# A block of convolution, expert routing and gating on 8 cores: no drain between the first and the convolution stage, other orders of the work in three loops

## The edit

1. First to second stage: the barrier is gone. The diagonals get their own memory over the `x` tiles, and VectorE builds the first two before the last two pooling blocks.
2. Convolution: the groups of a pair run in a new order, the statistics of the even block come one group before the pair's last, and the layer norm of that block is placed before the last evacuation. ScalarE goes block by block.
3. Router: the transposes stay behind the output products; the product comes after the gates of the next channel block.
4. The casts of expert 0's weights go from GpSimd to ScalarE. The bit search moves two of the four small operations ahead of the count. The loads of `Wco`, `Wpool` and `Wout` are issued after the fourth token tile. The final stage's transposes stand between the two halves of the gate product.

```diff
+    ORDER = ((0, 0), (0, 1), (1, 0), (1, 1), (2, 0), (3, 0), (2, 1), (3, 1))
+    DG_FREE = (2, 4, 7, 8)
 # placement
+    sd = Bump(nc, base, 143 * K + 4 * UW * 4, 206 * K)
+    dg = [sd.take("dg%d" % i, [128, 31, 128], BF16) for i in range(2)]
 # TensorE, convolution
-            barrier(e, 3 * s + 1)
+            e.wait_ge(sem["v"], 16 * (s + 1))
...
-                e.wait_ge(sem["cb"], 8 * (B // 2 + 1))
+                e.wait_ge(sem["cb"], 8 * (B // 2) + (6 if b % 2 == 0 else 8))
...
-                for i in range(4):
+                for pos, (i, bb) in enumerate(ORDER):
...
-                    if p == 1 and i == 0:
-                        statistics(0)
+                    if pos == 6:
+                        statistics(2 * p)
+                    if p == 1 and pos == 1:
                         statistics(1)
-            statistics(2)
             statistics(3)
 # TensorE, router
                         out_products(n)
                         if n > 16 * s:
-                            router(n - 1)
+                            router_transposes(n - 1)
+                    m = 4 * (b - 1) + j // 2
+                    if m >= 2 and j % 2 == 0:
+                        router_product(16 * s + m - 2)
 # VectorE, first stage and convolution
+                if b == 3:
+                    e.wait_ge(sem["tr"], 16 * (s + 1))
+                    e.wait_ge(sem["sw"], 16 * 3)
+                    build_dg(8 * s)
+                    build_dg(8 * s + 1)
                 if b >= 1:
                     pool_block(b - 1)
             pool_block(3)
-            barrier(e, 3 * s + 1)
...
+                evacuate(p, 0)
+                evacuate(p, 1)
+                build_dg(q + 2)
+                evacuate(p, 2)
+                evacuate(p, 3)
+                build_dg(q + 3)
+                evacuate(p, 4)
+                evacuate(p, 5)
+                evacuate(p, 6)
+                if p == 0:
+                    build_dg(q + 4)
                 layer_norm(2 * p)
+                evacuate(p, 7)
+                if p == 0:
+                    build_dg(q + 5)
                 layer_norm(2 * p + 1)
 # VectorE, bit search
+            rstep(e.scalar_tensor_tensor(out=tmp2[:], in0=half[bit % 2][:], scalar=-0.5 if bit < 23 else -1.0, in1=cand[:], op0=ALU.mult, op1=ALU.add))
+            rstep(e.tensor_scalar(out=half[(bit + 1) % 2][:], in0=half[bit % 2][:], scalar1=0.5, scalar2=None, op0=ALU.mult))
             count(nk)
-            rstep(e.tensor_scalar(out=tmp1[:], in0=cnt[:], scalar1=CAP - 0.5, scalar2=0.5 if bit < 23 else 1.0, op0=ALU.is_ge, op1=ALU.subtract))
-            rstep(e.tensor_tensor(out=tmp2[:], in0=tmp1[:], in1=half[:], op=ALU.mult))
-            rstep(e.tensor_tensor(out=cand[:], in0=cand[:], in1=tmp2[:], op=ALU.add))
-            rstep(e.tensor_scalar(out=half[:], in0=half[:], scalar1=0.5, scalar2=None, op0=ALU.mult))
+            rstep(e.scalar_tensor_tensor(out=tmp1[:], in0=cnt[:], scalar=CAP - 0.5, in1=half[bit % 2][:], op0=ALU.is_ge, op1=ALU.mult))
+            rstep(e.tensor_tensor(out=cand[:], in0=tmp2[:], in1=tmp1[:], op=ALU.add))
 # expert 0's weights
-        for c in range(12):
-            cast(0, c)                        # GpSimd
+            e.activation(out=WE[0][c // 4][:, 2 * (c % 4):2 * (c % 4) + 2, :], in_=stage[c % NST][:], func=AF.Copy).then_inc(sem["w0"], 1)
 # TensorE, final stage
-            r.then_inc(sem["gm"], 1)
-            if i + 1 < 32:
-                final_transposes(i + 1)
+                if h == 0 and i + 1 < 32:
+                    final_transposes(i + 1)
```

More of the change, by code:

```diff
@@ L159, in build @@
     c_act = sb.take("c_act", [128, 4, S], BF16)
-    dg = [sb.take("dg%d" % i, [128, 31, 128], BF16) for i in range(2)]
     conv_blk = [sb.take("conv_blk%d" % i, [128, 4, 512], F32) for i in range(2)]
+    sd = Bump(nc, base, 143 * K + 4 * UW * 4, 206 * K)
+    dg = [sd.take("dg%d" % i, [128, 31, 128], BF16) for i in range(2)]
+    sb = Bump(nc, base, 143 * K + 4 * UW * 4 + 2 * 31 * 256, 206 * K)
     sq = sb.take("sq", [128, 2, 512], F32)
@@ L220, in build @@
     ones_bf = rm.take("ones_bf", [128, 128], BF16)
-    base2, cand, half, cnt, tmp1, tmp2, need = [rm.take(n, [128, 32], F32)
-                                                for n in ("base2", "cand", "half", "cnt", "tmp1", "tmp2", "need")]
+    base2, cand, half0, half1, cnt, tmp1, tmp2, need = [rm.take(n, [128, 32], F32)
+                                                        for n in ("base2", "cand", "half0", "half1", "cnt", "tmp1", "tmp2", "need")]
+    half = (half0, half1)
     fw = Bump(nc, base, 8 * K, 56 * K)
@@ L273, in sp_program @@
                 e.dma_start(out=XT[n % NXT][:], in_=x[n * 128:(n + 1) * 128, :]).then_inc(sem["xld%d" % (n % NXT)], 16)
[L274 to L275 removed]
+            barrier(e, 2 * s + 1)
             for n in range(16 * s, 16 * s + 3):
@@ L291, in sp_program @@
                 e.wait_ge(sem["h2s%d" % k], 16 * 8 * (s + 1))
-            barrier(e, 3 * s + 3)
+            barrier(e, 2 * s + 2)
         e.dma_start(out=rtab[:], in_=rtab_d).then_inc(sem["rtb"], 16)
@@ L308, in sp_program @@
                 ch = 12 * ndirect(ex) + c12
-                if ch >= NST:
-                    e.wait_ge(sem["wc"], ch - NST + 1)
+                if ch >= 12 + NST:
+                    e.wait_ge(sem["wc"], ch - NST - 11)
+                elif ch >= NST:
+                    e.wait_ge(sem["w0"], ch - NST + 1)
                 e.dma_start(out=stage[ch % NST][:], in_=W32[m][ex, c * 256:(c + 1) * 256, :].rearrange("(k p) f -> p k f", p=128)).then_inc(sem["wl%d" % (ch % NST)], 16)
@@ L320, in sp_program @@
             load_f(i)
-        barrier(e, 7)
+        barrier(e, 5)
         for i in range(NFE, NF):
@@ L371, in convert @@
                             max_dma_last_dim=2048).then_inc(sem["wcv"], 16)
[L373 to L378, removed]
         for s in range(NSEQ):
@@ L386, in pool_program @@
                 mixing_root(4 * (n % 8), "ssq", "sroot", "rstd", n)
+                if n == 3:
+                    for k in range(4):
+                        e.dma_start(out=Wco[:, k, :], in_=w_co[k * 128:(k + 1) * 128, :]).then_inc(sem["wrest"], 16)
+                    for g in range(4):
+                        e.dma_start(out=Wpool[:, g, :], in_=w_pool[g, :, :]).then_inc(sem["wrest"], 16)
+                    for k in range(8):
+                        e.dma_start(out=Wout[:, k, :], in_=w_out[k * 128:(k + 1) * 128, :]).then_inc(sem["wrest"], 16)
                 if n % 16 in (4, 7, 10):
                     convert(8 * s + (n % 16 - 4) // 3)
-            barrier(e, 3 * s + 1)
+            e.wait_ge(sem["pu"], 16 * (s + 1))
             for k in range(8):
@@ L394, in pool_program @@
                 convert(pos)
-            barrier(e, 3 * s + 2)
+            barrier(e, 2 * s + 1)
             for n in range(16 * s, 16 * s + 16):
@@ L516, in pe_program @@
                         transposes_a(B + 1, jp)
-            barrier(e, 3 * s + 1)
+            e.wait_ge(sem["v"], 16 * (s + 1))
+            e.wait_ge(sem["sg"], 16 * (s + 1))
+            e.wait_ge(sem["ua"], 8 * (s + 1))
+            e.wait_ge(sem["ud"], 8 * (s + 1))
             def statistics(b):
                 B = 4 * s + b
-                e.wait_ge(sem["cb"], 8 * (B // 2 + 1))
+                e.wait_ge(sem["cb"], 8 * (B // 2) + (6 if b % 2 == 0 else 8))
                 if B >= 2:
@@ L532, in pe_program, with router_transposes @@
             for p in range(2):
-                for i in range(4):
+                for pos, (i, bb) in enumerate(ORDER):
+                    G = 16 * s + 8 * p + pos
+                    b = 2 * p + bb
                     e.wait_ge(sem["dg"], 8 * s + 4 * p + i + 1)
[L535 to L543, removed]
-                    if p == 1 and i == 0:
-                        statistics(0)
+                    if G >= 4:
+                        e.wait_ge(sem["cb"], G - 3)
+                    r = None
+                    for k in range(31):
+                        r = e.matmul(psf(G % 4), lhsT=dg[i % 2][:, k, :], rhs=vpad[:, i, b * 512 + k: b * 512 + k + 512], start=(k == 0), stop=(k == 30))
+                    r.then_inc(sem["cv"], 1)
+                    if pos == 6:
+                        statistics(2 * p)
+                    if p == 1 and pos == 1:
                         statistics(1)
-            statistics(2)
             statistics(3)
-            barrier(e, 3 * s + 2)
+            barrier(e, 2 * s + 1)
             e.wait_ge(sem["wa"], 16 * (16 + 16 * s))
             e.wait_ge(sem["wrest"], 16 * 16)
-            def router(n):
+            def router_transposes(n):
                 e.wait_ge(sem["h2"], n + 1)
@@ L560, in router, with router_product @@
                 r.then_inc(sem["tr2"], 1)
+            def router_product(n):
+                r = None
                 e.wait_ge(sem["h2T"], n + 1)
@@ L610, in pe_program @@
                         if n > 16 * s:
-                            router(n - 1)
```

(75 more changed lines are left out.)

19 lines of the change are left out of this document (4 added, 15 removed).

## The program it belongs to

```python
h = rms_norm(x, norm1_g)
z = h @ w_in                                   # glu_a | glu_b | pool_in | gate_conv | gate_pool
v = z[..., :512] * sigmoid(z[..., 512:1024])
v = depthwise_conv(v, conv_w, width=31) + conv_b
y_conv = silu(layer_norm(v)) @ w_conv_out
y_pool = (window_means(z[..., 1024:1536]) - z[..., 1024:1536]) @ w_pool * pool_scale
merged = sigmoid(gate_conv) * y_conv + sigmoid(gate_pool) * y_pool
x = x + merged @ w_out
h = rms_norm(x, norm2_g)
aff = softmax(h @ w_router)                    # 16 experts
top_val, top_idx = top_k(aff over the 2048 tokens of a sequence, 256 per expert)
x = x + scatter_add(top_val * swiglu_expert(h[top_idx]))
x = x + sigmoid(rms_norm(x) @ w_pg + b_pg) * rms_norm(p @ w_ple)
out = rms_norm(x, final_g)
```

## Baseline

| what | before |
|---|---|
| time, median of 3 (lowest, highest) | 2624.49 us (2623.09, 2668.1) |
| the profiled execution's own time, span | 2626.63 us, 2625.1 us |
| busy: PE, DVE, ACT, POOL | 73%, 40%, 27%, 26% |
| convolution products, first sequence | 215.4 to 360.8 us |
| first product of the third stage, first sequence | 404.5 us |
| third stage, first sequence, up to its last router product | about 404.5 to 710 us |
| selection, then experts, then the final stage | 1385, 1571, 2370 us to the end |
| one build of diagonals (DVE L1020) | 4.3 us |
| one block of pooling on VectorE (b = 2, b = 3), 185.1 to 210.7 us | 11.2, 14.4 us |
| one layer norm on VectorE with its waits (L1031 to L1046) | 15 to 19 us |
| granted clock of TensorE, mean of the core | 0.868 |

### Profiler output for the unedited kernel

One profiled execution on the slowest core, in us unless ns is written; L12 is line 12 of the kernel. 1 busy time (PEld: TensorE's weight loads), 2 busy tenths in 40 slices (PEclk: granted clock), 3 DMA queues, 4 the chain that ended last, 5 costly groups with the idle time before them and its releaser, 6 DMA issues.

```text
span 2625.1 us, 28456 instructions; the slowest of 8 cores (2596.0 to 2625.1 us)
## 1 busy us (share of the span) xinstructions
PE 1909.4 (73%) x9236; PEld 872.0 (33%) x9236; DVE 1040.2 (40%) x1505; ACT 716.0 (27%) x1060; POOL 670.4 (26%) x644
## 2 busy tenths in 40 slices
PE   3667768777557596587762129998889898886886
PEld 1333323333223242243330014444434344332332
DVE  1355434333325635443336652221212121125887
ACT  1210223333322002333430022221212121115775
POOL 3101000000111100000003005463545455344665
PEclk9788988888768798798885569999999899898999
DMA  9907201652394270044227108999999999984453
GB/s 184 149 11 100 29 0 41 113 105 80 110 156 88 44 85 0 32 81 93 73 84 226 61 17 249 266 273 266 283 263 274 275 272 271 283 177 146 163 163 111
DMA packets 144289, 373.93 MB, mean 142 GB/s; under 512 B 14992, under 2 KB 50704, under 8 KB 144144
## 3 DMA queue, kind: packets, MB, share of 16 engines
q1 hardware_dynamic: 88896, 268.97, 32.0%
q0 software_dynamic: 55248, 103.14, 25.6%
HBM read 348.57 MB, written 107.22 MB: 174 GB/s over the span
## 4 chain that ended last, share of the span: by engine, by line
PE 40%; DMA 18%; DVE 16%; issue 10%; ACT 7%; SPq 5%; POOL 3%; DVEq 1%; POOLq 0%; ACTq 0%
PE ps L492 12%; DMA stage<-w_exp_gate 8%; PE ps L542 7%; SPq L304 3%; PE ps L694 3%; PE ps L723 3%; DMA stage<-w_exp_down 3%; PE ps L672 3%; DMA WA<-w_in 3%; PE ps L677 3%; DMA stage<-w_exp_up 3%; PE ps L598 2%; PE ps L581 2%; SPq L311 1%; POOL we L352 1%
## 5 line engine op out<-in xcount | busy, mean ns | idle before, releaser
L492 PE MATMUL ps<-hT,WA 128*128 128x512 bf16 x1792 | 453.9, 416 | 82.5 <-ACTq L254 56.3
L352 POOL CAST we<-stage 128x2048 bf16<-128x2048 f32 x132 | 256.7, 1948 | 207.1 <-DMA stage<-w_exp_gate 102.0
L362 POOL TENSOR_SCALAR st<-st 128x1 f32<-128x1 f32 x64 | 13.4, 210 | 1154.9 <-ACT h2t L807 936.5
L542 PE MATMUL ps<-vpad,dg 128*128 128x512 bf16 x992 | 223.7, 388 | 101.2 <-DVE dg L1020 101.2
L492 PEld LDWEIGHTS ps<-hT,WA 128*128 128x128 bf16 x1792 | 186.4, 105 | 332.5 <-issue 160.9
L672 PE MATMUL ps<-xgT,we 128*128 128x512 bf16 x1024 | 243.6, 381 | 1.4 <-DVE xgT L1227 1.0
L677 PE MATMUL ps<-xgT,we 128*128 128x512 bf16 x1024 | 242.3, 379 | 0.0
L694 PE MATMUL ps<-we,hidT 128*128 128x512 bf16 x1024 | 238.2, 390 | 4.0 <-DVE hidT L1236 4.0
L1236 DVE TENSOR_TENSOR hidT<-ps,sge 128x512 bf16<-128x512 f32 x128 | 88.5, 691 | 356.6 <-PE ps L677 351.0
L864 ACT ACTIVATE sge<-ps 128x512 f32<-128x512 f32 x128 | 76.5, 597 | 361.4 <-PE ps L672 349.9
L542 PEld LDWEIGHTS ps<-vpad,dg 128*128 128x128 bf16 x992 | 98.0, 99 | 227.3 <-issue 115.3
(11 more groups left out here) (191 smaller groups left out, 2413.6 us busy)
## 6 DMA issues: line engine op xcount, KB each, us to landing
stage<-w_exp_gate SPq DMA_DIRECT2D x44, 1024.0 KB
stage<-w_exp_up SPq DMA_DIRECT2D x44, 1024.0 KB
stage<-w_exp_down SPq DMA_DIRECT2D x44, 1024.0 KB
we<-w SPq DMA_DIRECT2D x15, 2048.0 KB, 38.8
xtA<-x SPq DMA_DIRECT2D x40, 512.0 KB, 10.8
acc_scr<-x1t SPq DMA_DIRECT2D x32, 512.0 KB, 2.7
x<-acc_scr SPq DMA_DIRECT2D x32, 512.0 KB, 4.4
out<-ot SPq DMA_DIRECT2D x32, 512.0 KB, 4.8
```

The costliest lines, as they stand in the source:

```text
L352: e.tensor_copy(out=WE[ex % 2][c // 4][:, 2 * (c % 4):2 * (c % 4) + 2, :], in_=stage[ch % NST][:]).then_inc(sem["wc"], 1)
L492: r = e.matmul(psf(bank), lhsT=W[:, k, c0:c0 + 128], rhs=hT[:, k, b * 512:(b + 1) * 512], start=(k == 0), stop=(k == 7))
L542: r = e.matmul(psf(G % 4), lhsT=dg[i % 2][:, k, :], rhs=vpad[:, i, b * 512 + k: b * 512 + k + 512], start=(k == 0), stop=(k == 30))
```

## Expected

Up to the selection TensorE's chain was taken as the bound, broken by waits while ScalarE and VectorE work alone. Savings of 148 + 72 + 26 + 10 = 256 us, shaded to 240, gave 2385 us, range 2345 to 2440 us.

## Timing with the edit

New time over old: 0.927, so faster.

| | before | after |
|---|---|---|
| time, median of 4 (lowest, highest) | 2624.39 us (2623.09, 2668.1) | 2495.48 us (2424.23, 2558.08) |
| ratio after / before, 95% interval | | 0.927 [0.919, 0.935] |
| profiled execution: own time, span | 2626.63, 2625.1 us | 2424.23, 2422.7 us |

The ratio rests on the executions of 2424.23 and 2442.1 us: in the other two the cores of one die had a granted clock of about 0.82 and took over 2500 us, so the median of all four mixes two things, and the changed kernel is 7.3% faster where both dies run alike.

The account below looks back on a forecast made before the run.

Parts of the forecast that it names:

- new waits in the tighter third stage: Third stage: allowance for waits the change might create; the summed saving of 256 us was shaded to 240.
- The rival that it named: Third stage: exponential's chain holds rounds at 20 us, DMA contention eats other savings; about 2630 us; within 2% given 0.03.
- Router: Third stage: product one channel block later covers 24 waits, 7 us each, 168 less 20; about 148 us saved.
- The feared new stall: Third stage: the exponential with its table loads stays between TensorE's gates and the merge; 20 us taken off.
- The clock term: Third stage: 16 products after each wait take 5.58 us against 3.62 later; about 2 us more come back each time.
- Convolution: Convolution stage: shorter TensorE waits at start, between pairs and in the tail; 36 us per sequence, 72 us saved.
- The start: Before the first convolution group: of 31.4 us, 5 stay and about 9 return before the fifth; 17 us saved per sequence.
- Between the pairs: Convolution stage: TensorE's wait between pairs of blocks falls from 19 to about 9 us; 10 us saved per sequence.
- The tail from the last group to the third stage: End of convolution: even block's norm runs under the last groups; 44 falls to about 35 us, 9 saved per sequence.
- Selection: Selection: 23 rounds lose two 0.3 us steps, 14 us; casts on ScalarE free the mask, about 12 us.
- Final stage: Final stage: TensorE waits 44.6 us for copied transposes, but VectorE is nearly full; only about 10 us saved.
- Experts: Experts: bound by streaming weights, they keep their length; the DMA loads that move cost nothing.

Follow-up runs that it names:

- the run at a clock of 0.78: First run of the changed kernel with the old order inside the convolution stage put back; 2653.18 us, granted clock 0.78 on all eight cores.

## Review

### Why the prediction held in its main mechanisms and came out about 40 us too low

The forecast was 2385 us, 2345 to 2440 us, faster by over 2%. Measured: 2424.23 us in the profiled execution, a ratio of 0.927 (95% interval 0.919 to 0.935) and a median of all four of 2495.48 us, against 2624.39 us before. The main cause of the gain is the router product formed one channel block later: with it alone put back the kernel took 2549 us and the two third stages 305.0 and 308.9 us in place of 247.3 and 246.5. These stages, 305.2 and 304.6 us before, carry 116 of the 202 us between the profiled executions. The loss of the barrier (41 us), the new order in the convolution stage (about 20 to 27 us, both together 61) and the selection (23 us) carry the rest.

The prediction's terms added to 256 us saved and the measured savings to 202, so the terms were too large by 54 us in all. It stated 240, as it took off 16 us for new waits in the tighter third stage. Such waits stayed at 0.3 to 0.8 us per round, so a part of the nearness of 2385 to 2424 us is luck. The rival that it named, the exponential's chain holding each round at 20 us, did not come: a round is 14.0 us. Nor did the first stage grow (187.3 and 160.4 us against 184.2 and 161.1).

**Router: the mechanism was right, the count was wrong.** The prediction said that TensorE waits 5.1 us for ScalarE's copy 24 times, loses 2 us more each time to slow products, and would get 148 us back after 20 us for remaining stalls. It got back 116. The trace of the kernel before has such a wait 20 times, ten per sequence; the other twelve are of 1.4 to 2.9 us. And only 18 of the 20 could be covered: the tenth of each sequence stands where no gates are left to put in between, and it is still 5.16 and 5.24 us. 18 times 7 is 126, not 168. A round went from 20.3 to 14.0 us, and from the first to the eleventh router product the first sequence gained 62.5 us and the second 61.5. In the last token block, without gates, the waits behind the first stay at 2.87 us as well. In the first sequence that block took 39.6 us against 36.5 before, with slower products behind the same waits; in the second it took 36.9 against 36.6. The feared new stall (the exponential's table loads between gates and merge) did not come: the product waits 0.3 to 0.8 us.

**The clock term was right.** With 21 unused products filled into each wait, so that TensorE was busy while it waited as long for the copy, the 16 products behind it took 3.61 us in place of 5.6, at a granted clock of 1.00 (2.4 GHz) in place of 0.63, and the ten rounds took 184.8 us against 202.6 before and 140.1 in the changed kernel. So about 18 of the 62.5 us between the first and the eleventh product are clock and not wait. The Trainium skill, page "TensorE: Matmul & The Clock Gate", Part 1, says that the throttled clock is the default state and that activity releases it; the trace agrees, with a mean of 0.63, most of it at 1.2 GHz, over the 5.6 us behind an idle 5.1 us, and 2.4 GHz where the engine was kept busy.

**Convolution: forecast 72 us, measured 61.** The start was right: of 31.2 us of waiting before the first group of products 5.5 stayed and 6.75 came back before the fifth, 19 saved against 17 forecast. Between the pairs 19.1 us became 7.7, 11 saved against 10. The tail from the last group to the third stage went from 43.8 to 34.5 us as forecast, but the step that counted this as 9 us saved was wrong: the 7.1 us of the even block's statistics moved from the tail in among the groups, and TensorE does them there instead. Only about 2 us of the tail are a gain. The last wait did fall by 12.1 us (28.1 to 16.0 us), as one layer norm less stands in it. But that norm had not run under the last group: VectorE began it as the last group began (336.6 us), ended it at 351.0 us, and only then moved the last group's sums, finished at 343.0 us. So the wait before the last statistics grew from 1.1 to 8.9 us, and these statistics took 9.5 us in place of 7.3 behind that idle time. The three parts add to 32 us per sequence against 30.4 measured; the three groups behind the new wait of 6.75 us took 22.8 us in place of 20.1. Put back alone, the barrier cost 20.4 us per sequence (210.4 against 189.9 us for the stretch) and the old order 13.5 (203.4 us).

**Selection: right in size, the cost laid to the wrong operation in part.** Forecast 26 us, measured 23.3. With the casts of expert 0 back on GpSimd the selection was 9.9 us longer (forecast 12); the two steps taken from each of 23 rounds are the other 13.4 us by subtraction (forecast 14). The prediction named the mask, 2.42 us in place of 0.69. In the kernel before only two of the 23 masks were held up (2.31 and 2.42 us, 3.4 us in all), and most of the rest fell on 128x32 operations, which took up to 1.73 us in place of 0.18. The Trainium skill, page "SBUF — State Buffer", section "Who interferes with whom", says that a VectorE instruction with two SBUF inputs contends with a GpSimd instruction that reads SBUF, and that `tensor_reduce` never does on trn2; the trace agrees: 128x32 operations with two inputs took 1.75 to 1.88 us in place of 0.19 and ended 0.04 to 0.05 us after GpSimd's cast, and all 32 reductions out of PSUM took 0.69 us, with a cast beside some of them or not.

**Final stage: wrong.** Forecast 10 us, measured none (250.4 and 252.9 us; with the old order of the transposes put back alone, 254.4). The step took a wait of TensorE, 1.4 us per tile, for time that could be won. The transposes of the next tile stood ahead of the tile's last product in both orders, so from the first gate product to that last one it is 4.8 to 4.9 us either way, and what waits on it starts no sooner. That the loop behind that product sets the pace fits the rows and was not tested.

**Experts: 7 us shorter (798.9 and 791.5 us), forecast unchanged.** The kernels with a part undone have 785.5 to 802.0 us there (without the run at a clock of 0.78), so this is within the spread between cores. The loads of `Wco`, `Wpool` and `Wout`, issued later, were not put back alone; the stages around them give no sign of a cost.

### What to carry to other kernels

- Where one engine waits in each round for a short result of another, put the consumer behind the next block of independent work; then look at the last iterations, which have no such work, and leave them out of the count. Count the long waits one by one: here 24 were read out of a total of 134.0 us over 32 waits, and there were 20.
- A wait that ends several microseconds of idleness on TensorE costs more than its length: here 5.1 us of waiting cost about 2 us more in slow products.
- If work moves from a tail into the middle of a stage, subtract it there: a shorter tail is a gain only by what is really overlapped. Work placed ahead of an operation that another engine waits for delays that operation, as the layer norm ahead of the last evacuation did by 7.8 us. And a wait in the list of waits is worth something only if what the waiting engine does next starts the loop that sets the pace.

### What the runs showed of the hardware

- A barrier whose slowest member has 26 us of pooling left was worth 20.4 us per sequence, as five engines waited for work that only VectorE had.
- On one profiled core of the kernel with the old convolution order, TensorE was busy without a gap for 51 us of a third stage at a granted clock of 0.82, between its two levels of 1.2 and 2.4 GHz (0.5 and 1.0), and 16 products took 4.38 us in place of 3.62. The columns are the stretch, its length, the busy us (and count) of PE, PEld, DVE, ACT and POOL, the granted clock, the busy share of the DMA engines and GB/s:

```profile
389.00:440.00 51.00, 51.00 (x198) 21.20 (x197) 18.51 (x28) 13.70 (x21) 0.00 (x0) 0.82 0.08 26
```

The Trainium skill, page "TensorE: Matmul & The Clock Gate", Part 1, section "Seeing it yourself", describes a current limit of 13/16 of the clock, 0.81, when three or more cores of a die run dense products. The level agrees. But the same stage ran at 1.00 in the changed kernel's profiled execution, with all eight cores at the same work, so here the limit comes in some executions and not in others. Nor did it always hold for a whole die. In the same 51 us of this execution cores 0 and 1 stood at 0.82, while cores 2 and 3 of the same die, busy without a gap too, stood at 0.99 and 1.00. In one execution of the kernel before, cores 4 and 5 had a mean granted clock of 0.838 each and cores 6 and 7 of that die 0.872 each. In the changed kernel's execution of 2558.08 us all four cores of a die were low (0.815 to 0.828).
